# An expert's rows start at another place in each pair of experts

**Profile.** One profiled execution on the slowest core, in us unless ns is written; L12 is line 12 of the kernel. 1 busy time (PEld: TensorE's weight loads), 2 busy tenths in 40 slices (PEclk: granted clock), 3 DMA queues, 4 the chain that ended last, 5 costly groups with the idle time before them and its releaser, 6 DMA issues.

```text
span 602.5 us, 8972 instructions
## 1 busy us (share of the span) xinstructions
PE 524.1 (87%) x3523; PEld 312.8 (52%) x3523; DVE 267.7 (44%) x611; ACT 114.4 (19%) x217; POOL 83.4 (14%) x122
## 2 busy tenths in 40 slices
PE   0899999999999999999985899999998777778790
PEld 0778888888888886445553333433333232223340
DVE  5486978895451313573555222232322122101365
ACT  5421370100000452213120211111111001101021
POOL 2000413000000430211121021111120011100011
PEclk9999999999999979999977999999998899999996
DMA  8998238754444689045696799999999999997653
GB/s 300 392 426 352 89 67 122 212 232 182 147 184 150 224 327 400 16 183 176 219 386 270 271 378 418 416 414 414 416 417 417 418 413 419 412 398 277 209 204 148
DMA packets 35627, 173.46 MB, mean 288 GB/s; under 512 B 6828, under 2 KB 9036, under 8 KB 23472
## 3 DMA queue, kind: packets, MB, share of 16 engines
q1 hardware_dynamic: 27744, 153.44, 65.7%
q0 software_dynamic: 7840, 19.43, 10.1%
HBM read 164.13 MB, written 15.41 MB: 298 GB/s over the span
## 4 chain that ended last, share of the span: by engine, by line
PE 67%; SPq 16%; DMA 6%; DVE 5%; ACT 2%; issue 1%; POOL 0%; DVEq 0%; POOLq 0%; ACTq 0%
PE bank L1529 20%; PE bank L1828 10%; SPq L437 9%; PE bank L1715 9%; SPq L449 6%; PE bank L1857 5%; PE bank L1516 4%; DMA arena<-in_w_exp 4%; PE bank L1706 3%; PE bank L1571 2%; PE bank L1886 2%; PE bank L1811 1%; DMA arena<-in_x_prompt 1%; PE bank L1674 1%; PE bank L1668 1%
## 5 line engine op out<-in xcount | busy, mean ns | idle before, releaser
L1828 PE MATMUL bank<-arena 128*64 128x512 f32 x512 | 114.3, 594 | 13.9 <-DMA arena<-in_w_exp 12.8
L1529 PE MATMUL bank<-arena 128*128 128x272 f32 x512 | 120.1, 394 | 0.9 <-ACT arena L719 0.9
L946 DVE TENSOR_TENSOR arena<-arena 128x16 f32<-128x16 f32 (+13 forms) x203 | 96.1, 473 | 27.7 <-ACT arena L811 15.1
L1529 PEld LDWEIGHTS bank<-arena 128*128 128x128 f32 x512 | 96.4, 190 | 22.6 <-issue 3.3
L1828 PEld LDWEIGHTS bank<-arena 128*64 128x64 f32 x512 | 39.9, 137 | 85.8 <-issue 83.2
L1857 PE MATMUL bank<-arena 128*64 128x512 f32 x256 | 61.6, 624 | 17.1 <-issue 6.6
L1715 PE MATMUL bank<-arena 128*128 128x512 f32 x128 | 56.7, 596 | 0.0
L1401 DVE TENSOR_TENSOR arena<-arena,bank 128x256 f32<-128x256 f32 x16 | 6.7, 421 | 111.8 <-ACT arena L901 111.8
L1857 PEld LDWEIGHTS bank<-arena 128*64 128x64 f32 x256 | 19.1, 143 | 49.3 <-issue 39.9
L660 POOL DMA_INDIRECT expert_rows<-arena x16 | 16.2, 1014 | 197.7 <-DVE arena L1417 197.7
L1417 DVE COPY arena<-bank 128x512 f32<-128x512 f32 x16 | 11.1, 692 | 61.3 <-PE bank L1857 61.3
(11 more groups left out here) (192 smaller groups left out, 492.8 us busy)
## 6 DMA issues: line engine op xcount, KB each, us to landing
arena<-in_w_exp SPq DMA_DIRECT2D x64, 1024.0 KB, 23.3
arena<-in_w_exp SPq DMA_DIRECT2D x64, 512.0 KB, 18.1
arena<-in_w_ada SPq DMA_DIRECT2D x6, 2048.0 KB, 13.8
arena<-in_w_ada SPq DMA_DIRECT2D x12, 1024.0 KB, 8.6
arena<-in_w_in SPq DMA_DIRECT2D x4, 2048.0 KB, 20.7
arena<-in_w_out SPq DMA_DIRECT2D x2, 2048.0 KB, 8.8
arena<-expert_rows SPq DMA_DIRECT2D x4, 1024.0 KB, 8.0
arena<-in_x_prompt SPq DMA_DIRECT2D x4, 512.0 KB, 5.5
```

The source lines that it names most:

```text
L946: link(V.tensor_tensor(out, a, b, op))
L1529: ins = mm(bk[:, 0:HTOK], w[:, k, P * f:P * (f + 1)], hT[:, k, HTOK * h:HTOK * (h + 1)], start=(k == 0), stop=(k == KT - 1))
L1828: ins = mm(out[CAP * e:CAP * (e + 1), :], x[:, 4 * h + kk, CAP * e:CAP * (e + 1)], slot[(2 * c + e) % NSLOT][h][:, kk, :], start=(h == 0 a ...
```

**Timings so far.**

| what | value |
|---|---|
| time, median of 3 runs (lowest to highest) | 606.75 us (601.68 to 606.86) |
| the profiled execution: its own time, its span | 604.56 us, 602.5 us |
| busy share of the span: PE, DVE, ACT, POOL | 87%, 44%, 19%, 14% |
| share of the chain that ended last: PE, SyncE's DMA queue, DMA | 67%, 16%, 6% |
| moved by DMA over the span | 173.46 MB, 288 GB/s |
| weight loads of the experts, from issue to landing (median) | 23.3 us (halves of gate and up), 18.1 us (halves of down) |
| indirect DMA, from issue to landing (median) | 9.7 us (gather), 7.9 us (scatter), 16 of each |

**Task.**

```python
def _moe(h, w_rg, b_rg, w_re, b_re, w_gate, w_up, w_down):
    t = h.reshape(-1, shp[-1])                     # 544 tokens x 1024
    ...                                            # g_idx: one of 4 groups
    top_v, top_i = lax.top_k(le_sel, TOP_K)        # two of its 8 experts
    w_k = jax.nn.softmax(top_v, axis=-1) * g_prob[:, None]
    e_idx = g_idx[:, None] * EXPERTS_PER_GROUP + top_i
    combine = jnp.einsum('tk,tke->te', w_k, jax.nn.one_hot(e_idx, N_EXPERTS, dtype=f32))
    out = jnp.zeros(t.shape, f32)
    for e in range(N_EXPERTS):
        he = jax.nn.silu(t @ w_gate[e]) * (t @ w_up[e])    # 1024 -> 256
        out = out + combine[:, e:e + 1] * (he @ w_down[e]).astype(f32)
```

**Modification.** In each pair c the ranks are compared with a rotated row of numbers: rank 0 lies at place 4 * (3c mod 8) of its expert's 64 places, and the places behind it wrap around at 64. The starts of pairs 0 to 7 are 0, 12, 24, 4, 16, 28, 8 and 20, and those of pairs 8 to 15 the same. For the rotation the row of numbers is written as 0 to 63 twice, in the 128 columns that it had before. Nothing else is changed.

```diff
-            for out, pattern, base, mult in ((iota, [[1, P]], 0, 0), (w32, [[-1, NE]], NE, 0),
+            for out, pattern, base, mult in ((iota, [[0, 2], [1, CAP]], 0, 0), (w32, [[-1, NE]], NE, 0),
...
                 if c >= 2:
                     dve.wait_ge(idx_done, count(p, c - 1))
-                V.tensor_tensor(onehot[c % 2], iota[:, 0:CAP].unsqueeze(1).unsqueeze(1).to_broadcast([P, 5, 2, CAP]),
+                turn = CAP - 4 * (3 * c % 8)
+                V.tensor_tensor(onehot[c % 2], iota[:, turn % CAP:turn % CAP + CAP].unsqueeze(1).unsqueeze(1).to_broadcast([P, 5, 2, CAP]),
                                 posm[:, :, 2 * c:2 * c + 2].unsqueeze(3).to_broadcast([P, 5, 2, CAP]),
                                 ALU.is_equal).then_inc(oh_ready, 1)
```

**Predicted.** Expert weights arriving in SBUF through full DMA engines were taken to bound the late expert loop. Of 3.9 us lost to uneven engines about 1.0 us would stay, some 3 us gained: 606.75 - 3.2 = 603.5 us, range 599.0 to 606.8.

**Effect.** New time over old: 0.9929, so faster.

The kernel takes 600.20 us (median of 7 runs, 598.34 to 602.80) where the kernel before takes 606.31 us beside it (7 runs, 601.68 to 607.01). Over all these runs the ratio is 0.9929, with a 95% interval of 0.9900 to 0.9959: about 4.3 us faster. The medians alone lie 6.1 us apart, since the runs of the kernel before fall into two bunches (601.68 to 603.10 and 606.31 to 607.01 us); the means of the same runs, 604.80 and 600.41 us, lie 4.4 us apart. The profiled executions differ by 6.2 us, 596.3 us of span against 602.5 us, and not all of that is the change: the first gate matmul of the expert loop starts at 331.06 us where it started at 332.61 us. Of this 1.55 us the change can't be the cause: a load of the adaLN weights is issued at 39.80 us already where it was issued at 41.65 us, long before the first gather at some 325 us.

What follows compares the result with a forecast made beforehand.

Steps and rivals of the forecast that it cites:

- the bound: Late in the expert loop: expert weights arriving in SBUF bound the kernel, with the 16 DMA engines full at 413 GB/s.
- which engine serves a place: Gathers and scatters of the expert loop: place q goes to engine q modulo 16, so low places load their engines more.
- the fall of the DMA share over ten microseconds: After the last load's issue by 537.09 us: share falls from 0.98 over 0.63 to 0.28, engines stopping at different times.
- the rule's 9.5 us: Gathers and scatters over all experts: first engine's surplus over the last, 32 x 2 x 15/16 x 0.16 us.
- the four starts 0, 12, 8 and 4: Pair starts modulo 16: the surplus is shared by four engines each and the spread falls to 1.9 us.
- the spread: End of the expert loop: ten microseconds between engines' stops cost the last landing some 3.9 us; about 1.0 us stays.
- The forecast itself took off 3.2 us: Last 7.10 us of matmuls and all behind them come some 3 us earlier: 606.75 - 3.2 = 603.5 us.
- the middle of the loop gains nothing: Middle of the expert loop: no gain, since its engines were never idle.
- The other risk: Last load: moved surplus hits an engine already late, landing 2 us later, time 608.8 us; no chance of its own given.

**Why the prediction came out right with a wrong rule.**

**What was right.** The prediction named the bound rightly: the DMA of the expert weights sets the end of the expert loop, and it ends with the DMA engine that has the most behind it. The trace has 16 steps of the semaphore of the load that the last expert's matmuls wait for, taken as the ends of the 16 engines' shares. Before the change they lie over 16.2 us, the last one 8.3 us after their mean; with it over 7.8 us, the last one 4.0 us after the mean. These 4.35 us are the main cause of the gain: from the loop's first matmul to the last step pass 212.2 us in place of 216.8, 4.6 us less, and all behind takes as long as it did (52.95 against 52.93 us). The ratio of the times, 0.9929, says about 4.3 us. That the gain is due to the engines' loads and not to the turn is shown by two kernels. With the ranks dealt evenly to eight groups of four places, and no turn, it took 599.86 us (ratio 0.9922); with a turn of 32 places in every second pair 604.93 us (0.9990), with the steps spread over 16.2 us as before. The measured 600.20 us lie within the range of 599.0 to 606.8 us, near its lower end.

**The step that failed: which engine serves a place.** The prediction had place q on engine q modulo 16, and took the fall of the DMA share over ten microseconds for its proof, as that rule gives 9.5 us. The rule is wrong. By it the kernel with the evenly dealt places should have become 3 us slower; it became 0.8% faster. What fits all runs is that four neighbouring places go to one engine and the groups of four go round eight engines, the first expert's 64 places on one eight and the second's on the other. By these groups the fullest engine stands 10.3 us above the mean before and 3.0 us with the change, where the last steps show 8.3 and 4.0. This agrees with the rule of the Trainium skill ("DMA: Bandwidth & Descriptors", section "The descriptor swizzle"), stated there for one 1 MiB transfer to 128 partitions. That it is four neighbours with one engine and not eight with two, and that each expert of a pair has its own eight engines, no run shows by itself. The turns of the change, 0, 12, 24, 4, 16, 28, 8 and 20 places, are the groups 0, 3, 6, 1, 4, 7, 2 and 5, each of the eight once. Modulo 16 they are only the four starts 0, 12, 8 and 4, so the prediction's rule gave no reason for all eight.

**The term that was mis-sized: the spread.** Ten microseconds of falling share weren't the whole spread, which is 16.2 us. Behind the load on which the chain waits, each engine still had the other half of the gate and up weights and the down weights, 2 MB or 131 KB an engine, at 25.8 GB/s some 5 us. So the engine that was done first, at 533.2 us, had work until about 538 us, where the fall begins (the first step of the last down weights comes at 537.2 us); and at 548.28 us the next loads were issued and the share rose again, so that the end of the late ones wasn't seen. That the rule's 9.5 us matched the ten was chance. For the last engine's lag 3.9 us were read from the share where the steps show 8.3, and 1.0 us was to remain where 4.0 do. The two errors, 4.4 and 3.0 us, largely cancel: 2.9 us forecast for this term, 4.35 us measured. So that the size came out near is luck as well. The forecast itself took off 3.2 us and not the 2.9 us that its terms give.

**A step that held only in part: that the middle of the loop gains nothing.** The engines together are no faster there: the mean step of the last load comes 208.5 us after the loop's start before and 208.2 us with the change. But the kernel gains its time there, as a load is done only with its last engine, and that one falls behind bit by bit: the last step stood 2.7 us above the mean for a load issued at 393.1 us and 7.6 us for one issued at 497.7 us; with the change 2.5 and 4.2 us. These are the issues of the same four loads by SyncE's queue, before and after (start us, us, what):

```profile
492.07 10.59 SPq L437 DMA_DIRECT2D arena<-in_w_exp  x4
485.99 10.57 SPq L437 DMA_DIRECT2D arena<-in_w_exp  x4
```

They come 6.1 us earlier, of which 1.55 us were there at the start of the loop. And a full share was no proof that nothing can be gained or lost: in a kernel that put eight ranks on one group of four places, the most uneven placing, the share read 1.00 and 1.01 between 440 and 520 us while the engines moved 390 to 403 GB/s in place of 413 to 419, the mean step came at 214.0 us, and the time was 611.86 us (ratio 1.0117).

**The other risk** that was named, a late engine that gets more by the turn (608.8 us), didn't come true on these counts: the last step came 4.35 us closer to the mean.

**What to carry to other kernels.**

In this kernel a gather or scatter with empty places loads the DMA engines unevenly when its rows are packed from the first place, and while the engines are full with other loads the fullest one sets the pace. Deal the rows to the groups of places that share an engine, by a permutation of the row of numbers that the ranks are compared with; it costs no instruction (8972 before and after), and here was worth 0.7 to 0.8%. Read the imbalance from the 16 steps of one large load's semaphore rather than from the fade of a mean share, and test a rule for it with a placing that the rule calls worse.

**What the hardware showed unexpectedly.**

A mean DMA share over 1 doesn't mean that all engines are at their rate: 1.01 stood beside 390 GB/s in one kernel, 1.02 beside 419 GB/s in another; in the first, 71 of 2250 packets of 8 KB took over 0.5 us, where the median is 0.31 us. And a placing of only 4.5 MB of gathered rows and as much of scattered ones (1,088 rows of 4 KB each way), 5% of the 173 MB that the kernel moves, shifted the landing of the last weights between 212.2 and 224.8 us after the loop's start.
